# Three stages without a wait for their stores at the end, loads in another order behind them, and own raw buffers for two ending steps of the last down projection

**Profiler page.** The page is one execution under the profiler, slowest core; times in us unless marked ns, Lnnn a source line. Parts: engine busy times, 40 slices in busy tenths (PEclk is TensorE's granted clock), DMA queues, the critical chain, the costliest instruction groups (busy, mean ns, idle before and its releaser), DMA issues. The chain is left out here.

```text
span 3042.7 us, 46001 instructions
## 1 busy us (share of the span) xinstructions
PE 2854.2 (94%) x17614; PEld 2401.2 (79%) x17614; DVE 1854.9 (61%) x2964; ACT 1208.9 (40%) x2126; POOL 333.4 (11%) x273
## 2 busy tenths in 40 slices
PE   8999967988989999999989989799988999999997
PEld 6888856886878888788868867699977888887886
DVE  4111125683789999836389872255538899996365
ACT  3211125762354444422246742355433444443221
POOL 0000037330000000000000001355410000000000
PEclk9999989998999999999989989899998999999999
DMA  4222234334322222264422521532033122224443
GB/s 168 93 99 96 71 135 133 90 99 174 103 91 84 84 83 83 105 213 145 152 98 91 169 89 71 170 112 86 16 135 118 68 84 84 83 84 180 145 145 138
DMA packets 150494, 339.70 MB, mean 112 GB/s; under 512 B 35953, under 2 KB 69937, under 8 KB 139697
## 3 DMA queue, kind: packets, MB, share of 16 engines
q1 hardware_dynamic: 120128, 299.52, 28.7%
q10 hardware_dynamic: 30192, 37.82, 3.6%
HBM read 252.17 MB, written 85.10 MB: 111 GB/s over the span
## 5 line engine op out<-in xcount | busy, mean ns | idle before, releaser
L308 PE MATMUL even_in_acc<-even_in_w_hi,even_x_hi 128*128 128x512 f32 x576 | 225.0, 391 | 13.8 <-DVE even_x_lo L266 13.8
L272 DVE TENSOR_TENSOR even_in_w_lo<-even_in_w_raw,even_in_w_hi 128x512 fp32r<-128x512 f32 x72 | 49.6, 691 | 291.6 <-ACT even_in_w_hi L229 291.6
L310 PE MATMUL even_in_acc<-even_in_w_hi,even_x_lo 128*128 128x512 f32 x576 | 224.8, 390 | 0.0
L309 PE MATMUL even_in_acc<-even_in_w_lo,even_x_hi 128*128 128x512 f32 x576 | 224.8, 390 | 0.0
L1011 DVE TENSOR_TENSOR ffn_a_lo<-ffn_a_raw,ffn_a_hi 128x512 fp32r<-128x512 f32 x82 | 56.7, 692 | 220.2 <-ACT ffn_a_hi L911 214.7
L911 ACT CAST ffn_a_hi<-ffn_a_raw 128x512 fp32r<-128x512 f32 x80 | 49.8, 623 | 305.0 <-PE ffn_down_acc L956 285.9
L1097 POOL TENSOR_TENSOR ffn_down_rstd<-ffn_down_rstd,ffn_down_power 128x1 f32<-128x1 f32 x16 | 15.0, 940 | 1373.0 <-DVE ffn_down_rstd L1031 1373.0
L308 PEld LDWEIGHTS even_in_acc<-even_in_w_hi,even_x_hi 128*128 128x128 f32 x576 | 108.6, 189 | 36.2 <-issue 13.7
L310 PEld LDWEIGHTS even_in_acc<-even_in_w_hi,even_x_lo 128*128 128x128 f32 x576 | 108.5, 188 | 22.8
L309 PEld LDWEIGHTS even_in_acc<-even_in_w_lo,even_x_hi 128*128 128x128 f32 x576 | 108.6, 189 | 22.5
L956 PE MATMUL ffn_down_acc<-two_hi,ffn_a_hi 128*128 128x512 f32 x352 | 109.1, 392 | 2.6 <-DVEq L1004 2.6
(11 more groups left out here) (568 smaller groups left out, 8293.1 us busy)
## 6 DMA issues: line engine op xcount, KB each, us to landing
ffn_w_raw<-in_ffn_up SPq DMA_DIRECT2D x42, 1024.0 KB, 4.9
ffn_down_w_raw<-in_ffn_down SPq DMA_DIRECT2D x84, 512.0 KB, 3.6
ffn_a_raw<-hidden SPq DMA_DIRECT2D x88, 256.0 KB, 3.7
even_in_w_raw<-in_ev_w_in SPq DMA_DIRECT2D x18, 1024.0 KB, 5.7
hp<-even_in_stage ACTq DMA_DIRECT2D x18, 1024.0 KB, 4.2
even_out_w_raw<-in_ev_w_out SPq DMA_DIRECT2D x24, 512.0 KB, 3.6
hidden<-even_mixed SPq DMA_DIRECT2D x22, 512.0 KB, 2.6
ffn_w_raw<-in_od_w_qkv SPq DMA_DIRECT2D x11, 1024.0 KB, 5.7
```

What stands on the lines that cost most here:

```text
L272: dve.tensor_tensor(at(w_lo, k), w_raw[:, k], f32(at(w_hi, k)), ALU.subtract).then_inc(lo_ready, 1)
L308: pe.matmul(acc[:, h, t], xhi[:, k, tok], at(w_hi, k), start=(k == 0), stop=False)
L309: pe.matmul(acc[:, h, t], xhi[:, k, tok], at(w_lo, k), start=False, stop=False)
L310: mm = pe.matmul(acc[:, h, t], xlo[:, k, tok], at(w_hi, k), start=False, stop=(k == KD - 1))
```

**Timings so far.**

| | us |
|---|---|
| median of 3 runs (lowest, highest) | 3044.08 (3043.35, 3044.32) |
| the profiled execution: its own time, its span | 3044.43, 3042.7 |
| PE busy in the span | 2854.2 (94%) |
| DVE busy, ACT busy, POOL busy | 1854.9 (61%), 1208.9 (40%), 333.4 (11%) |
| PE's wait at the start of `ret`, ended by DVE `ret_rot` | 20.1 |
| PE's wait at the start of `odd_gate` | 6.3 |
| PE's wait at the start of `gdn`, ended by the load of `gdn_x_t` | 13.8 |
| PE's waits in the last four slices of `ffn_down` | 2.1 and 2.8 |
| 1 MB stores of `hp` from issue to landing, median | 4.2 |
| from the issue of `odd_gate`'s last store (1930.36) to the first instruction of `gdn` (1932.19) | 1.83 |
| last four slices: start to start of two pairs of matmuls, as a rule; the first three behind the last wait | 0.455; 0.57, 0.84, 0.85 |
| last four slices: DVE from the add of one tile to that of the next (3013.26, 3019.51, 3025.77, 3031.63) | 5.9 to 6.3 |
| stores of `kv` from issue to landing, median | 3.2 |

**Computes.**

```python
def _even_mixer(x, positions, w_in, w_out):
    hproj = x @ w_in
...
    ya = _rms(_retention(qa, ka, _heads(va, RET_HEADS).astype(F32)))
    ya = (_merge(ya) * jax.nn.silu(ga.astype(F32))).astype(x.dtype)
...
    yb = _merge(_dilated_attention(qb, kb, _heads(vb, DIL_HEADS))).astype(x.dtype)
    return jnp.concatenate([ya, yb], -1) @ w_out

def _odd_mixer(x, w_in, conv_w, a_log, dt_bias, norm_w, w_out):
    hproj = x @ w_in
    qkv = jax.nn.silu(_causal_dwconv(hproj[..., :3 * GDN_W], conv_w))
    gate = hproj[..., 3 * GDN_W:4 * GDN_W]
...
    o = _rms(_gated_delta_rule(q, k, v, beta, g)) * norm_w.astype(F32)
    o = (_merge(o) * jax.nn.silu(gate.astype(F32))).astype(x.dtype)
    return o @ w_out

def _conv_ffn(x, w_up, conv_w, conv_b, w_down):
    hproj = _causal_dwconv(x @ w_up, conv_w) + conv_b
    gate, val = hproj[..., :D_FF], hproj[..., D_FF:]
    return (jax.nn.silu(gate) * val) @ w_down

def reference(...):
    for layer in range(DEPTH):
...
        x = _layernorm(DN_ALPHA * x + mix, ln1_g[layer], ln1_b[layer])
        ffn = _conv_ffn(x, ffn_w_up[layer], ffn_conv_w[layer], ffn_conv_b[layer], ffn_w_down[layer])
        x = _layernorm(DN_ALPHA * x + ffn, ln2_g[layer], ln2_b[layer])
    return x
```

**Modification.** Three stages no longer share one way of ending. `even_in` and `odd_qkv` end without waiting for their last stores, whose semaphores now live for the whole kernel; the readers wait for them instead. In `ret` the first loads of `hp` are issued ahead of the two constants, and the waits for constants stand later in the programs of DVE and POOL. In `gdn` the first `gc_row` and `x_t` are loaded ahead of the constants, POOL cuts the decay ahead of the diagonals, and ACT runs a small Exp at its start. In the last down projection the second and third of the last four slices get raw buffers of their own; the order of loads at its end is then: activations of these two between the halves, weights of the second, slice 18, weights of the third, slice 21.

```diff
@@ -782,6 +782,9 @@
             a_hi_more, a_lo_more = (sc.sbuf(f"a_{part}_more", [P, 2, HALF], F32R) for part in ("hi", "lo"))
+            w_raw_more = sc.sbuf("w_raw_more", [P, 2, D])
+            a_raw_more = sc.sbuf("a_raw_more", [P, 2, HALF])
+            w_more_in, a_more_in = ([sc.sem(f"{part}_more_in{i}") for i in range(2)] for part in ("w", "a"))
         y = sc.sbuf("y", [P, TT, D])
@@ -831,6 +834,12 @@
 
+        def raws(e):
+
+            if e in (1, 2):
+                return a_raw_more[:, e - 1], w_raw_more[:, e - 1], a_more_in[e - 1], w_more_in[e - 1], 16
+            return a_raw[:, e // 2], w_raw[:, e // 2], a_in[e // 2], w_in[e // 2], 16 * (2 * KP - ENDING // 2 + 1)
+
         besides = () if spread or hi is not None else (HALF_T + 1, HALF_T + 3)
@@ -884,10 +893,26 @@
                     sp.wait_ge(a_stored[s], 16 * KP)
-            for hf in range(2):
-                with sp.Fori(3 - 3 * hf, KP) as i:
-                    for s in range(2):
-                        load(hf * k_tiles + 2 * i + s, 2 * i + s, s, hf)
+            def load_a_more(i):
+                sp.dma_start(a_raw_more[:, i], rows.dram[k_tiles - ENDING + 1 + i, :, HALF:2 * HALF]).then_inc(a_more_in[i], 16)
+
+            def load_w_more(i):
+                sp.dma_start(w_raw_more[:, i], w[k_tiles - ENDING + 1 + i]).then_inc(w_more_in[i], 16)
+
+            with sp.Fori(3, KP) as i:
+                for s in range(2):
+                    load(2 * i + s, 2 * i + s, s, 0)
+            if spread:
+                load_a_more(0)
+                load_a_more(1)
+            with sp.Fori(0, KP - ENDING // 2) as i:
+                for s in range(2):
+                    load(k_tiles + 2 * i + s, 2 * i + s, s, 1)
+            if spread:
+                load_w_more(0)
+                load(2 * k_tiles - ENDING, k_tiles - ENDING, 0, 1)
+                load_w_more(1)
+                load(2 * k_tiles - ENDING + 1, k_tiles - 1, 1, 1)
             for t in range(TT) if spread else (0, 1, 2, 3, 4, 6, 5, 7):
@@ -912,14 +937,13 @@
             for e in range(ENDING):
-                k = k_tiles - ENDING + e
                 if e in (0, 3):
                     act.wait_ge(step_done, 2 * k_tiles - ENDING + 1 + e // 2)
-                if rows:
-                    act.wait_ge(a_in[k % 2], 16 * (KP + k // 2) + 16)
-                act.copy(parts(e)[0], a_part(k, k % 2, 1)).then_inc(hi_ready, 1)
-                act.wait_ge(w_in[k % 2], 16 * (KP + k // 2) + 16)
-                act.copy(parts(e)[2], w_raw[:, k % 2]).then_inc(hi_ready, 1)
+                a_from, w_from, a_landed, w_landed, count = raws(e)
+                act.wait_ge(a_landed, count)
+                act.copy(parts(e)[0], a_from).then_inc(hi_ready, 1)
+                act.wait_ge(w_landed, count)
+                act.copy(parts(e)[2], w_from).then_inc(hi_ready, 1)
             if following:
@@ -1004,13 +1028,21 @@
 
-            def split_lo(hf, k, s, into=None):
+            def split_lo(hf, k, s):
                 step = hf * k_tiles + k
-                ah, al, wh, wl = into or (a_hi[:, s], a_lo[:, s], w_hi[:, s], w_lo[:, s])
                 dve.wait_ge(hi_ready, 2 * step + 1)
-                dve.tensor_tensor(al, a_part(k, s, hf), f32(ah), ALU.subtract).then_inc(lo_ready, 1)
+                dve.tensor_tensor(a_lo[:, s], a_part(k, s, hf), f32(a_hi[:, s]), ALU.subtract).then_inc(lo_ready, 1)
                 dve.wait_ge(hi_ready, 2 * step + 2)
-                dve.tensor_tensor(wl, w_raw[:, s], f32(wh), ALU.subtract).then_inc(lo_ready, 1)
+                dve.tensor_tensor(w_lo[:, s], w_raw[:, s], f32(w_hi[:, s]), ALU.subtract).then_inc(lo_ready, 1)
+
+            def split_lo_ending(e):
+                step = 2 * k_tiles - ENDING + e
+                ah, al, wh, wl = parts(e)
+                a_from, w_from = raws(e)[:2]
+                dve.wait_ge(hi_ready, 2 * step + 1)
+                dve.tensor_tensor(al, a_from, f32(ah), ALU.subtract).then_inc(lo_ready, 1)
+                dve.wait_ge(hi_ready, 2 * step + 2)
+                dve.tensor_tensor(wl, w_from, f32(wh), ALU.subtract).then_inc(lo_ready, 1)
 
@@ -1068,8 +1100,7 @@
             for e in range(ENDING):
-                k = k_tiles - ENDING + e
-                split_lo(1, k, k % 2, parts(e))
+                split_lo_ending(e)
             if following:
...
@@ -1236,6 +1267,7 @@
     NBH = 2 * DIL_HEADS
+    hp_stores = 16 * (EV_IN // NB) + 16
     with ExitStack() as ctx:
@@ -1292,9 +1324,6 @@
         def _(sp):
-            sp.dma_start(mask[:], mask_dram).then_inc(consts_in, 16)
-            sp.dma_start(factor[:], factor_dram).then_inc(consts_in, 16)
-
             def load_qk(n, s):
@@ -1308,9 +1337,14 @@
 
+            sp.wait_ge(hp_stored[0], hp_stores - 16)
             load_qk(0, 0)
+            sp.dma_start(factor[:], factor_dram).then_inc(consts_in, 16)
+            load_vg(0, 0)
+            sp.dma_start(mask[:], mask_dram).then_inc(consts_in, 16)
             load_qk(1, 1)
-            load_vg(0, 0)
+            for h in range(2):
+                sp.wait_ge(hp_stored[h], hp_stores)
             with sp.Fori(0, TT // 2 - 1) as i:
@@ -1324,7 +1358,6 @@
             dve.memset(eps[:], EPS).then_inc(power_set, 1)
-            dve.wait_ge(consts_in, 32)
 
@@ -1367,6 +1400,7 @@
             rotate(0, 0)
+            dve.wait_ge(consts_in, 32)
             by_chunks(dve, body)
@@ -1374,7 +1408,6 @@
             pool.sem_inc(qk_rot, 2)
-            pool.wait_ge(consts_in, 32)
             pool.wait_ge(power_set, 2)
@@ -1397,6 +1430,7 @@
                 pool.wait_ge(kv_done, 1 + n)
+                pool.wait_ge(consts_in, 32)
                 pool.tensor_tensor(scaled[:], rot[:, s], factor[:].unsqueeze(2).broadcast_to([P, 2 * H, RET_DK]),
@@ -1476,6 +1510,8 @@
             act.sem_inc(gate_ready, 1)
+            for h in range(2):
+                act.wait_ge(hp_stored[h], hp_stores)
 
...
@@ -1930,7 +1966,6 @@
         feat_stored = [sc.sem(f"feat_stored{s}") for s in range(2)]
-        stored = [sc.sem(f"stored{s}") for s in range(2)]
         quarter_stored, quarter_in, quarter_hi = (sc.sem(f"quarter_{n}") for n in ("stored", "in", "hi"))
@@ -2220,8 +2255,6 @@
                 take_rows(2 * LAST + g)
-            for s in range(2):
-                act.wait_ge(stored[s], 16 * ((n_tiles - Q) // 2))
 
...
@@ -2584,6 +2617,7 @@
         o_norm = sc.sbuf("o_norm", [P, H])
+        warm = sc.sbuf("warm", [P, 1])
         bank = sc.psum("bank", [P, 8, NB])
@@ -2638,7 +2672,7 @@
         def _(sp):
-            def load_chunk(m):
+            def load_turned(m):
                 s = m % 2
@@ -2652,9 +2686,15 @@
                 sp.dma_start(x_t[:, s], feat[:, :, m * P:(m + 1) * P].rearrange("h d t -> d h t")).then_inc(x_t_in[s], 16)
+
+            def load_rows(m):
+                s = m % 2
                 if m > 1:
...
                     sp.wait_ge(v_s_done, H * (m - 1))
+                if m == 0:
+                    for h in range(2):
+                        sp.wait_ge(kv_stored[h], 16 * H)
                 sp.dma_start(x[:, s].rearrange("p h d -> p (h d)"), kv[m]).then_inc(x_in[s], 16)
@@ -2663,17 +2703,20 @@
 
+            load_turned(0)
             sp.dma_start(first[:], first_dram.rearrange("l p n -> p l n")).then_inc(consts_in, 16)
             sp.dma_start(joins[:], joins_dram.rearrange("l p n -> p l n")).then_inc(consts_in, 16)
-            load_chunk(0)
+            load_rows(0)
             sp.dma_start(weight[:], norm_w.broadcast_to([P, P])).then_inc(weight_in, 16)
-            load_chunk(1)
+            load_turned(1)
+            load_rows(1)
             following.load(sp)
...
                 load_gate(m - 2)
-                load_chunk(m)
+                load_turned(m)
+                load_rows(m)
             load_gate(TT - 2)
@@ -2923,6 +2966,7 @@
 
+            act.activation(warm[:], exp_rest[:, 0, 0:1], ACT.Exp)
             act.wait_ge(consts_set, 1)
@@ -3110,9 +3154,9 @@
             pool.wait_ge(consts_set, 3)
+            cut_decay(0)
             pool.wait_ge(consts_in, 32)
             diagonals(0)
-            cut_decay(0)
             for h in range(2):
@@ -3193,6 +3237,8 @@
         gate_stored = [top.sem(f"gate_stored{s}") for s in range(2)]
+        kv_stored = [top.sem(f"kv_stored{s}") for s in range(2)]
+        hp_stored = [top.sem(f"hp_stored{s}") for s in range(2)]
         h_stored = [[top.sem(f"h{layer}_stored{s}") for s in range(2)] for layer in range(2)]
@@ -3208,7 +3254,8 @@
                 project_tokens(nc, "even_in", x_hi, x_lo, t["ev_w_in"], EV_IN // NB, hp, t["x_turned"],
-                               lambda sc, lent: rotary_tables(sc, t["positions"], t["inv_freq"], cos, sin))
+                               lambda sc, lent: rotary_tables(sc, t["positions"], t["inv_freq"], cos, sin),
+                                stored=hp_stored)
             with ExitStack() as shared:
@@ -3217,7 +3264,7 @@
             _, _, chunk_decay = retention_constants()
```

(12 more changed lines are left out.)

**Effect.** The edit hardly moved the run time (-0.46%).

The changed kernel takes 3028.85 us (median of 5 runs, 3024.53 to 3030.55), beside 3043.35 us for the kernel before in the same comparison: a ratio of 0.9954, 95% interval 0.9942 to 0.9965, which is 14.0 us less (10.7 to 17.6). The profiled executions have spans of 3042.7 and 3027.1 us, 15.6 us apart.

A forecast was written before the change was run, and what follows sets the result against it. TensorE, busy 94% of the span, was taken as the bound, only its idle time winnable: 5.0 us (ret), 3.1 (odd_gate), 1.5 (gdn) and 6.4 (last four slices) sum to 16.0 us, giving 3028 us, between 3023.5 and 3033.

The forecast's parts named there:

- The ending: Last four slices of the last down projection: earlier load of the last slice's weights and what follows, counted as 6.4 us.
- 5.3 us of waits: Last four slices: last weights load out near 2993.7 instead of 3000.87, TensorE needing that slice at about 3005.5: 5.3 us.
- 0.9 us of slow matmuls: Last four slices: TensorE's first three pairs behind the gap, slower than 0.455 us a pair elsewhere, give 0.9 us more.
- 0.3 us of VectorE's chain: Last four slices: VectorE's tile chain gives 0.3 us; its some 6.2 us a tile stays unchanged.
- Start of ret: First load of hp goes out earlier, without the wait for the last store and with the mask behind it: 5.0 us.
- 4.6 us for the earlier load: Beginning of ret: hp's first load goes out near 411.4 instead of 416.04, 4.6 us earlier.
- 0.5 us for the mask behind it: Beginning of ret: placing the mask behind the first load of hp saves another 0.5 us.
- Start of odd_gate: From the store of kv to the next stage's first instruction, 4.90 us shrink to 1.8 us: 3.1 us gained.
- The rest of the seam: Beginning of odd_gate: 1.8 us should do between the store of kv and the next stage's first instruction.
- Start of gdn: Without the constants ahead of it, feat's load moves about 1.4 us up; counted as 1.5 us.
- the table load of 1.28 us overlaps: Beginning of gdn: the 1.28 us table load is hidden, and the products of x_t bound this stretch.
- The rival: Three stage starts only move their waits to the next loads, early ending loads delay slice 18: 4 us left, 3040 us; chance 0.04.

**Why the prediction was right, and where its terms were off.**

The prediction said 3028 us, a gain of 16.0 us made of 5.0 us at ret, 3.1 us at odd_gate, 1.5 us at gdn and 6.4 us in the last four slices. Measured were 3028.85 us, a ratio of 0.9954 (0.9942 to 0.9965), and in the two traces 5.06, 2.89, 0.82 and 6.97 us. The closeness of the total is partly luck: two terms at ret were off in opposite directions, gdn came short where the ending went over, and outside the four places the traces differ by up to 2.9 us either way. The main cause of the measured gain is TensorE's idle time at three places, the start of ret, the start of odd_gate and the last four slices, gone in two ways: the ending's two waits with the slow matmuls behind them (with the last down projection alone the kernel was 7.3 us faster, its ending 6.66 us shorter), and the time in which a stage's start waited for the stores of the one before (with only those waits put back, ret's first matmul came 3.18 us later and that of odd_gate 2.87 us later).

**The ending (said: 5.3 us of waits, 0.9 us of slow matmuls, 0.3 us of VectorE's chain, totalled as 6.4 us; they sum to 6.5).** The first two terms hold within 0.01 us. The last slice is taken up 4.08 us behind the first ending matmul instead of 9.39 us, 5.31 us; the first tile then ends another 0.90 us earlier, because its three pairs of matmuls on the last slice start 0.455 us apart and not 0.57, 0.84 and 0.85 us. VectorE's chain was mis-sized: from the add of the first tile to that of the last it takes 17.59 us now (2998.39 to 3015.98), 5.86 us a tile and not the 6.2 us that were taken as unchanged; before it took 18.37 us (3013.26 to 3031.63). Of the 0.78 us, 0.30 us was the wait of the second tile's add for the slowed matmuls, as said, and 0.38 us a longer wait for GpSimd's power in the second tile (0.88 us before the last operation, in all the others 0.50 us), whose cause the trace does not show. 5.31 + 0.90 + 0.78 = 6.99 of 6.97 us measured. That the arrival of the last slice sets this stretch, and not a sum of two waits, was shown by holding back that load alone: the third slice kept its own buffer and its early load, and 4.36 of the 6.97 us were lost, 2.95 us as a later start and 1.36 us as slow matmuls at a granted clock of 0.54. The Trainium skill, in "TensorE: Matmul & The Clock Gate", section "Part 1: The HAM clock gate", says that an idle engine falls to half its clock and comes back only under work; the trace agrees, with 0.85 us a pair for some pairs behind a wait of 2.79 us, in the kernel before and in the one with the held-back load, and about 0.455 us in the rest of the ending.

**Start of ret (said: 4.6 us for the earlier load, 0.5 us for the mask behind it).** The load went out 4.71 us earlier (1.77 us instead of 6.48 us behind the last store) and the way from its issue to VectorE's first operation shrank by 0.35 us (6.28 to 5.93 us). The total is right, partly by luck. With the old load order and open stores the first matmul came 3.26 us earlier than before, with the new order and the old waits 1.88 us earlier, with both 5.06 us: the order did over a third of it, more than the 0.5 us for the mask and the 0.86 us of the two constants' issues in the trace before. The forecast counted that the stores in flight would cost nothing. They cost 0.70 us: 5.93 us from the load's issue to VectorE's start with them in flight, 5.23 us once they had landed. Against that, the new order, with mask and factor out of the way of the first load, gave 1.05 us on that way (6.28 to 5.23 us, stores landed in both) instead of 0.5 us. Two terms off by about as much, in opposite directions.

**Start of odd_gate (said 3.1 us, measured 2.89 us).** The wait for the last store of kv was the whole of it: 5.25 us from that store to the first matmul, 2.36 us without it, 5.23 us with only the waits put back. The rest of the seam was sized at 1.8 us and measured 2.02 us, from the store (1815.93) to the next stage's first instruction (1817.95); that is the missing 0.2 us. The kv stores, 512 KB each, take 3.2 us to land at the median, and those of hp, 1 MB each, 4.2 us in the trace before. The Trainium skill, "DMA: Bandwidth & Descriptors", section "Anatomy of one DMA — SWDGE (gpsimd) path", gives about 2.0 us of fixed cost and bytes over 436 GB/s, for that path; for 512 KB that is an estimate of 3.2 us and for 1 MB one of 4.4 us, and the medians here, from ScalarE's queue, agree within 0.2 us. So a stage that ends with such a wait pays mostly for a landing that no engine needs yet.

**Start of gdn (said 1.5 us, measured 0.82 us).** The load of x_t goes out 1.74 us earlier, more than the 1.4 us that were forecast, but from its issue to the first matmul there are 8.87 us instead of 7.95 us. That the load shares the transfer engines with the gate's last store of 1 MB, out 2.20 us before it, is the likely reason but was only argued. Three profiles with the old order show 11.89, 12.23 and 12.71 us from that store to the matmul, three with the new 11.07, 11.31 and 10.92 us: 1.2 us in the mean, between the forecast and the single pair. The forecast also said that the table load of 1.28 us overlaps and that the products of x_t bound this stretch. That step was wrong for the kernel before. The first operation of VectorE that needs both the products and the decay, before:

```profile
1944.96 0.69 DVE L2969 TENSOR_TENSOR gdn_b_mat<-gdn_bank,gdn_decay 128x512 f32<-128x512 f32 x1 [10.54 <-ACT gdn_decay L2858]
```

and after:

```profile
1936.48 0.69 DVE L3012 TENSOR_TENSOR gdn_b_mat<-gdn_bank,gdn_decay 128x512 f32<-128x512 f32 x1 [9.13 <-PE gdn_bank L2730]
```

Before, ScalarE's decay ended that wait, with the table load of 1.28 us right ahead of it on ScalarE; after, the products end it. The operation comes 13.19 us behind the gate's last store instead of 14.60 us, 1.41 us earlier, and ScalarE begins the decay 10.02 us behind that store (1933.31) instead of 12.02 us (1942.38). GpSimd's part of the decay, which ScalarE takes up, begins 7.57 us behind the store (1930.86) instead of 8.28 us (1938.64), 0.71 us earlier, and with the 1.28 us of the table load out of the way that makes up the 2.00 us. Without them, going by these lines, the decay would still have held VectorE's operation at about 14.6 us; no run moves the load of x_t alone. At the first matmul of odd_out, behind all of gdn, the three profiles with the old order lie at 309.7 to 311.5 us behind the gate's last store and the three with the new at 307.1 to 309.6 us, 1.9 us apart in the mean, but each group scatters by about as much.

**The rival (three starts only moving their waits, 3040 us)** fell: the gain at the start of ret is still there at the stage's end, 5.52 us at the first matmul of dilated attention (117.36 to 111.84 us behind the last store of hp). The pieces do not add, though. With only the waits put back that matmul is 3.8 us earlier than before, with only the load orders put back 4.6 us, with neither put back 5.5 us and, in the run with the held-back last load, whose code is the same here, 4.8 us. One stage later, at the first matmul of even_out, the same four stand at 3.1, 6.1, 7.4 and 6.0 us. So the open stores gained more than the sum of the four places counts, in dilated attention, which was left out of the forecast and where the clock granted in the first 15 us was 0.69 to 0.72 in the three kernels with open stores and 0.55 to 0.56 in the three that wait. With one profile for each kernel this is a grouping and not a proof; its cause, and what inside ret gives part of the difference back, stay open.

**What to carry to other kernels.**

A stage's end should wait for what the next stage overwrites or reads at once, not for its stores: give the stores' semaphores a longer life and let the reader wait, and count with what such a wait cost here at the next stage's first matmul: 2.87 us behind 512 KB stores, and 3.18 us behind 1 MB stores, where the next load went out 3.88 us earlier and lost 0.70 us to the stores still in flight. Put the load that heads the next chain in front of constants that are needed later (1.80 us at ret). When one input of an operation is moved earlier, look at what its other input waits for: at gdn the decay, and not the loaded block, came last before the change. Where TensorE consumes several slices in a row, move the load of the last slice out early above all: held back alone it cost 4.36 of the 6.97 us, 1.36 us of that as matmuls behind its wait at a granted clock of 0.54.

**What the runs showed of the hardware.**

TensorE's clock fell behind a single wait of 2.79 us, in the kernel with the last slice's load held back: granted 0.54 over the next 3.4 us, with pairs of 128x512 matmuls 0.85 us apart. In the kernel before it fell behind two waits, of 2.06 and 2.79 us. Behind the first of those two, of 2.06 us, the pairs still started 0.57 and 0.47 us apart:

```profile
3006.31 0.73 PE L972 MATMUL ffn_down_acc<-ffn_down_w_hi_more,ffn_down_a_hi_more 128*128 128x512 f32 x2 [2.06 <-DVE ffn_down_w_lo_more L1013]
3006.88 0.63 PE L972 MATMUL ffn_down_acc<-ffn_down_w_lo_more,ffn_down_a_hi_more 128*128 128x512 f32 x2
3007.35 0.62 PE L972 MATMUL ffn_down_acc<-ffn_down_w_hi_more,ffn_down_a_lo_more 128*128 128x512 f32 x2
```

and the granted clock of that stretch was 1.00:

```profile
3006.30:3008.10 1.80, 1.66 (x6) 1.00 1.05 429
```

Issues of transfers are not of one length: the second issue of ret's block took 1.00 us in the three kernels with open stores (the load of small after the change, the constant factor with the old load orders) and 0.43 us in the three where the stores had landed. With the old load orders that is why the two constants held the load up by 1.43 us and not by 0.86 us. It does not explain all of the 0.70 us that the first load lost to the stores in flight: that load's own issue took 0.34 us either way, and it landed 4.7 us behind it instead of 3.9 us.
